# A two-layer decoder step on eight cores: layer 0's gated sums, residual updates and feed-forward products kept in PSUM banks

### What does this kernel compute?

```python
for l in range(DEPTH):                      # two layers, D_MODEL 1024, D_FF 2816
    h = rms_norm(x, g_mix[l]);  z = h @ w_in[l]
    # y_a: gated convolution, y_b: retention, y_c: latent attention
    x = x + (sig(gA)*y_a + sig(gB)*y_b + sig(gC)*y_c) @ w_out[l]
    hf = rms_norm(x, g_ffn[l])
    x = x + (silu(hf @ w_gate[l]) * (hf @ w_up[l])) @ w_down[l]
    pg = sigmoid(rms_norm(x, g_ple[l]) @ w_ple_gate[l])
    x = x + pg * (p[l] @ w_ple_proj[l])
```

### What does the change do?

In layer 0, the intermediate tiles of three places stay in the PSUM bank that TensorE filled, or in a free one:

- The last gated sum multiplies in place in the bank, adds `mix` in the bank, ScalarE copies `s_hi` from the bank, and `s_lo` is made from it one tile later (`mix_split`); that frees the bank. The second gated sum multiplies in place too and adds into `mix`.
- Residuals (`new_x`): the new x is written to `xT` and copied back into the bank; `h_lo` is made from the bank as soon as ScalarE's `h_hi` of that tile is there, and frees the bank. For ple_proj the product with the gate is in place, and `h_lo` is that of layer 1. TensorE's first chunk of the next stage waits for the freed banks in place of `h_low`.
- Feed-forward: up times `rstd` stays in its bank, ScalarE writes the sigmoid to bank 4 or 5, gate times sigmoid goes to `zt`, and the product with up to bank 6 or 7, from where `a_hi` and `a_lo` are made.
- ScalarE waits for `x_kept` per tile; the last `cut_to` of layer 0 goes one block less far.

The diff, cut to its core:

```diff
-                chunks("w_out", range(8), s_, lambda k: pe.wait_ge(mix_low.s, mix_low.at(l, k + 1)))
-                chunks("ffn_in", range(2), h, h_there(1))
+                chunks("w_out", range(8), s_, freed("mla_out"))
+                chunks("ffn_in", range(2), h, freed("w_out"))
...
+                        if w:
+                            act.wait_ge(x_kept.s, x_kept.at(l, (w - 1) * KT + k + 1))
...
+                    if stage == "ffn_in":
+                        out = bank[4 + m // 2 % 2][:, 0:T]
                     sigmoid(out, et[:, m % 4, :], zt[:, m % 4, :]).then_inc(exp_ready.s, 1)
...
-                    copy(s_hi[:, k, :], mix[:, k, :]).then_inc(mix_high.s, 1)
+                    copy(s_hi[:, k, :], bank[(C["mla_out"] + k) % 4][:, 0:T]).then_inc(mix_high.s, 1)
...
-                    act.wait_ge(ffn_a.s, ffn_a.at(l, f + 1))
-                    copy(a_hi[:, f, :], zt[:, 2 * f % 4, :]).then_inc(ffn_high.s, 1)
+                    act.wait_ge(chunk_free.s, C["ffn_in"] + 2 * f + 2)
+                    copy(a_hi[:, f, :], bank[6 + f % 2][:, 0:T]).then_inc(ffn_high.s, 1)
...
-                cut_to(B["ple_proj"] + 2 + AHEAD)
+                cut_to(B["ple_proj"] + 1 + AHEAD)
...
+                def new_x(stage, w, gain, l_next):
+
+                    for m in range(KT):
+                        c = C[stage] + m
+                        z = bank[c % 4][:, 0:T]
+                        v.wait_ge(chunk_ready.s, c + 1)
+                        if w == 3:
+                            tt(z, z, gate[:, m, :], ALU.mult).then_inc(dve_step.s, steps.one())
+                            settled()
+                        tt(xT[:, m, :], z, xT[:, m, :], ALU.add).then_inc(x_kept.s, 1)
+                        v.wait_ge(x_kept.s, x_kept.at(l, (w - 1) * KT + m + 1))
+                        v.tensor_copy(z, xT[:, m, :]).then_inc(dve_step.s, steps.one())
+                        settled()
+                        v.wait_ge(h_high.s, h_high.at(l_next, w % 3 * KT + m + 1))
+                        stt(h_lo[:, m, :], z, col(l_next, gain, m), h_hi[:, m, :].bitcast(F32), ALU.mult, ALU.subtract).then_inc(chunk_free.s, 1)
...
+                def mix_split(m):
+
+                    v.wait_ge(mix_high.s, mix_high.at(l, m + 1))
+                    tt(s_lo[:, m, :], bank[(C["mla_out"] + m) % 4][:, 0:T], s_hi[:, m, :].bitcast(F32), ALU.subtract).then_inc(chunk_free.s, 1)
...
-                        tt(zt[:, m % 4, :], bank[c % 4][:, 0:T], gate[:, m, :], ALU.mult).then_inc(chunk_free.s, 1)
-                        v.wait_ge(chunk_free.s, c + 1)
-                        ins = tt(mix[:, m, :], mix[:, m, :], zt[:, m % 4, :], ALU.add)
...
+                        z = bank[c % 4][:, 0:T]
+                        tt(z, z, gate[:, m, :], ALU.mult).then_inc(dve_step.s, steps.one())
+                        settled()
+                        if not last:
+                            tt(mix[:, m, :], z, mix[:, m, :], ALU.add).then_inc(chunk_free.s, 1)
+                            continue
+                        tt(z, z, mix[:, m, :], ALU.add).then_inc(mix_done.s, 1)
+
+                        if 1 <= m <= 4:
+                            mix_split(m - 1)
...
                 for f in range(FT):
...
+                    g = zt[:, 2 * f % 4, :]
+                    up = C["ffn_in"] + 2 * f + 1
+                    u = bank[up % 4][:, 0:T]
+                    take("ffn_in", 2 * f)
                     if f:
                         low(f - 1)
+                    v.wait_ge(chunk_ready.s, up + 1)
+                    tt(u, u, rstd[:, :], ALU.mult).then_inc(dve_step.s, steps.one())
                     sigmoid_there("ffn_in", f)
-                    tt(zt[:, g % 4, :], zt[:, g % 4, :], et[:, g % 4, :], ALU.mult).then_inc(dve_step.s, steps.one())
+                    tt(g, bank[4 + f % 2][:, 0:T], g, ALU.mult).then_inc(dve_step.s, steps.one())
                     settled()
-                    taken("ffn_in", up)
-                    tt(zt[:, g % 4, :], zt[:, g % 4, :], zt[:, up % 4, :], ALU.mult).then_inc(ffn_a.s, 1)
+                    tt(bank[6 + f % 2][:, 0:T], u, g, ALU.mult).then_inc(chunk_free.s, 1)
                 low(FT - 1)
```

More of the change, by code:

```diff
@@ L657, in wide_layer, with freed @@
                 s_ = (s_hi, s_lo)
-                def h_there(w):
-                    return lambda k: pe.wait_ge(h_low.s, h_low.at(l, w * KT + k + 1))
-                chunks("glu", range(2), h, h_there(0))
+                def freed(stage):
+                    return lambda k: pe.wait_ge(chunk_free.s, C[stage] + k + 1)
+                chunks("glu", range(2), h, lambda k: pe.wait_ge(h_low.s, h_low.at(l, k + 1)))
                 token_sums(l, 0)
@@ L880, in wide_layer @@
                     stream_chunk("ffn_out", m, FT, (a_hi, a_lo), (lambda k: pe.wait_ge(ffn_low.s, ffn_low.at(l, k + 1))) if m == 0 else None)
-                chunks("ple_gate", range(2), h, h_there(2))
+                chunks("ple_gate", range(2), h, freed("ffn_out"))
                 token_sums(l, 2)
@@ L1055, in wide_chunks @@
                         chunk(C[stage] + m, [(B[stage] + m, k * P) for k in range(KT)], h, wait_k=wait_k if m == 0 else None)
[L1058 removed]
+                wide_chunks("k", range(2), lambda k: pe.wait_ge(chunk_free.s, C0[l - 1]["ple_proj"] + k + 1))
                 token_sums(l, 0)
@@ L1932, in gate_take, with gated_sum @@
                     take(stage, m)
-                def gated_sum(stage, done=None, first=False):
+                def mix_split(m):
+                    v.wait_ge(mix_high.s, mix_high.at(l, m + 1))
+                    tt(s_lo[:, m, :], bank[(C["mla_out"] + m) % 4][:, 0:T], s_hi[:, m, :].bitcast(F32), ALU.subtract).then_inc(chunk_free.s, 1)
+                def gated_sum(stage, first=False, last=False):
                     for m in range(KT):
@@ L1942, in gated_sum @@
                             continue
-                        tt(zt[:, m % 4, :], bank[c % 4][:, 0:T], gate[:, m, :], ALU.mult).then_inc(chunk_free.s, 1)
-                        v.wait_ge(chunk_free.s, c + 1)
-                        ins = tt(mix[:, m, :], mix[:, m, :], zt[:, m % 4, :], ALU.add)
[L1946 to L1958, removed]
+                        z = bank[c % 4][:, 0:T]
[7 more added lines that the diff above has]
+                            mix_split(m - 1)
+                    if last:
+                        for m in range(4, KT):
+                            mix_split(m)
+                split_x("g_mix")
                 v.memset(u_ext[:, :, 0:TAPS - 1], 0.0).then_inc(dve_step.s, steps.one())
@@ L2206, in wide_layer @@
                     gate_take("ple_gate", m)
-                for m in range(KT):
-                    c = C["ple_proj"] + m
-                    sigmoid_there("ple_gate", KT - 1)
-                    v.wait_ge(chunk_ready.s, c + 1)
-                    tt(zt[:, m % 4, :], bank[c % 4][:, 0:T], gate[:, m, :], ALU.mult).then_inc(chunk_free.s, 1)
-                    v.wait_ge(chunk_free.s, c + 1)
-                    tt(xT[:, m, :], xT[:, m, :], zt[:, m % 4, :], ALU.add).then_inc(x_there.s, 1)
+                sigmoid_there("ple_gate", KT - 1)
+                new_x("ple_proj", 3, "g_mix", l + 1)
             def sample_query(l, qs):
@@ L2357, in wide_take @@
                     v.wait_ge(chunk_free.s, c + 1)
-                for k in range(KT):
-                    v.wait_ge(h_high.s, h_high.at(l, k + 1))
-                    stt(h_lo[:, k, :], xT[:, k, :], col(l, "g_mix", k), h_hi[:, k, :].bitcast(F32), ALU.mult, ALU.subtract).then_inc(h_low.s, 1)
                 add_squares(l, 0)
```

44 lines of the change are left out of this document (18 added, 26 removed).

### What did one profiled run look like?

One profiled execution on the slowest core, in us unless ns is written; L12 is line 12 of the kernel. 1 busy time (PEld: TensorE's weight loads), 2 busy tenths in 40 slices (PEclk: granted clock), 3 DMA queues, 4 the chain that ended last, 5 costly groups with the idle time before them and its releaser, 6 DMA issues.

```text
span 1243.2 us, 16222 instructions; the slowest of 8 cores (1232.0 to 1243.2 us)
## 1 busy us (share of the span) xinstructions
PE 1004.6 (81%) x6269; PEld 814.6 (66%) x6269; DVE 747.2 (60%) x1040; ACT 603.0 (49%) x1120; POOL 694.4 (56%) x287
## 2 busy tenths in 40 slices
PE   3967765899878799898898998788887798679865
PEld 3966754789855689898888998675444493322232
DVE  4798699354464454477777014944885665636674
ACT  3622335356455555544554547335567345335554
POOL 3764335049610026757777977357884516747576
PEclk9978897899977899899999999799788788789977
DMA  8743330255410014564444574337784406479873
GB/s 288 229 142 102 104 101 18 68 161 182 151 44 1 1 52 162 160 212 158 158 155 160 172 225 153 102 120 244 230 234 136 135 1 204 150 244 323 297 239 121
DMA packets 55957, 190.64 MB, mean 153 GB/s; under 512 B 8390, under 2 KB 11782, under 8 KB 55240
## 3 DMA queue, kind: packets, MB, share of 16 engines
q1 hardware_dynamic: 52808, 183.00, 46.2%
q0 software_dynamic: 288, 4.72, 1.2%
q10 hardware_dynamic: 2784, 1.89, 0.5%
HBM read 186.51 MB, written 3.07 MB: 152 GB/s over the span
## 4 chain that ended last, share of the span: by engine, by line
PE 35%; DVE 23%; ACT 11%; issue 5%; DMA 4%; POOL 2%; ACTq 0%; DVEq 0%
PE bank L601 7%; PE bank L602 7%; PE bank L603 7%; DVE zt L2197 4%; DMA w_raw<-in_stream 4%; ACT w_hi L1307 4%; DVE zt L2194 3%; PE bank L1024 2%; PE bank L1009 2%; POOL w_lo L589 2%; PE bank L1010 2%; DVE x_sel L2376 1%; ACT et L1315 1%; PE bank L958 1%; DVE zl L2323 1%
## 5 line engine op out<-in xcount | busy, mean ns | idle before, releaser
L589 POOL TENSOR_TENSOR w_lo<-w_raw,w_hi 128x1024 fp32r<-128x1024 f32 x281 | 692.2, 2485 | 528.7 <-ACT w_hi L1307 528.3
L1307 ACT ACTIVATE w_hi<-w_raw 128x1024 fp32r<-128x1024 f32 x295 | 306.6, 1051 | 218.0 <-DMA w_raw<-in_stream 110.9
L601 PE MATMUL bank<-h_hi,w_hi 128*128 128x258 f32 x1032 | 307.6, 298 | 69.0 <-DVE zt L1909 24.7
L602 PE MATMUL bank<-h_lo,w_hi 128*128 128x258 f32 x1032 | 300.4, 291 | 0.0
L603 PE MATMUL bank<-h_hi,w_lo 128*128 128x258 f32 x1032 | 299.3, 290 | 0.0
L601 PEld LDWEIGHTS bank<-h_hi,w_hi 128*128 128x128 f32 x1032 | 203.9, 198 | 77.4 <-issue 37.2
L602 PEld LDWEIGHTS bank<-h_lo,w_hi 128*128 128x128 f32 x1032 | 205.1, 199 | 0.2
L603 PEld LDWEIGHTS bank<-h_hi,w_lo 128*128 128x128 f32 x1032 | 204.7, 198 | 0.0
L1925 DVE SCALAR_TENSOR_TENSOR yconv<-u_ext,vecs,yconv 128x256 f32<-128x256 f32 x124 | 107.1, 913 | 0.6
L1909 DVE TENSOR_TENSOR zt<-bank,rstd 128x258 f32<-128x258 f32 x108 | 42.7, 417 | 62.6 <-PE bank L603 57.4
L1009 PE MATMUL bank<-w_hi,h_halves 128*97 128x512 f32 (+1 forms) x113 | 54.3, 481 | 16.7 <-DVE h_halves L2348 10.0
(11 more groups left out here) (441 smaller groups left out, 1916.5 us busy)
## 6 DMA issues: line engine op xcount, KB each, us to landing
w_raw<-in_stream SPq DMA_DIRECT2D x331, 512.0 KB, 4.4
tab<-in_tab SPq DMA_DIRECT2D x1, 1734.0 KB, 23.1
xT<-in_x SPq DMA_DIRECT2D x1, 1032.0 KB, 5.2
uk<-in_uk SPq DMA_DIRECT2D x2, 512.0 KB, 7.5
uv<-in_uv SPq DMA_DIRECT2D x2, 512.0 KB, 9.2
out_ret_p<-ret_stage ACTq DMA_DIRECT2D x2, 512.0 KB, 6.8
uk_t<-in_ukt SPq DMA_DIRECT2D x2, 512.0 KB, 7.3
out_ckv_o<-ckvT ACTq DMA_DIRECT2D x2, 258.0 KB, 4.2
```

The source lines that it names most:

```text
L589: pool.tensor_tensor(w_lo[n % RAW][:, :], w_raw[n % RAW][:, :], w_hi[SPLIT_NO[n] % HIGH][:, :].bitcast(F32), ALU.subtract)\
L601: a = mm(out, w[0], rhs[0], start=first, stop=False)
L602: mm(out, w[0], rhs[1], start=False, stop=False)
L1307: return A(out, in_, ACT.Copy, **kw)
```

### How fast was the old version?

| | before |
|---|---|
| median of 3 runs | 1268.6 us (1267.25 to 1268.8) |
| profiled execution, span of its slowest core | 1243.2 us (all cores 1232.0 to 1243.2) |
| TensorE busy | 1004.6 us, 81% |
| VectorE busy | 747.2 us, 60% |
| GpSimd busy | 694.4 us, 56% |
| ScalarE busy | 603.0 us, 49% |
| chain that ended last: TensorE, VectorE, ScalarE, issue | 35%, 23%, 11%, 5% |

### What happened to the run time?

Run time went down by 2.3%.

The changed kernel ran at a ratio of 0.9769 to the kernel before (95% interval 0.9744 to 0.9795): 1268.6 x 0.9769 is 1239.3 us, against 1237.0 predicted. Its four runs have a median of 1257.66 because two of them fell into a disturbed state of the chip; the ratio leaves those out, and the other two took 1237.08 and 1238.61. So the gain is 29.3 us, by the interval 26.0 to 32.5, where the sum had 31.6. A third gave 0.9872: there the change is worth little more than half. Most of what follows is about that.

The account below looks back on a forecast made before the run. VectorE operations with two SBUF operands, waiting for POOL's products, were taken to bound ffn_in's ring; gains of 6.4 (A), 23.7 (B) and 1.5 (C and D) sum to 31.6, so 1268.6 - 31.6 = 1237 us; range 1228 to 1248.

Parts of the forecast that it names:

- the sum: Predicted total gain over the changed stages: 6.4 + 23.7 + 1.5 = 31.6 us.
- The cause: VectorE operations with both operands in SBUF wait until the POOL product under way has ended; a bank operand escapes that.
- A: Gated sum to w_out's first result: no operation has two SBUF operands any more, gain 6.4 us.
- three matmuls and the drain: Work put behind the last s_lo before w_out's first result: from 500.45 to 501.1.
- B: w_out's first result to ffn_out's last: TensorE becomes the bound, 233.9 to 210.2 us, gain 23.7.
- Rival 1: POOL's round holds ffn_in through waits for w_hi: 5.8 to 6.2 us per turn, up to 10 us lost; chance 0.13.
- C: ple_gate, from ffn_out's last result: 27.0 to 24.9 us, gain 2.1, less 0.6 for TensorE's lower clock level.
- D: ple_proj and the step into layer 1: one serial round of 1.84 us per tile, 14.7 against 14.8, nothing gained.
- rival 2: x_sel slips in front of POOL; its four blocked operations lose 2 us each: 1229; chance 0.08.
- The 25.4 us: Median of the runs, 1268.6, above the profiled execution's span, 1243.2; carried over unchanged.
- Rival 4: Granted clock falls while TensorE is dense from 500 to 711; at 0.81 it costs 49 us: 1286; chance 0.05.
- a mean of 0.87: Granted clock over the 210.2 us of B below which the clock rival decides: 210.2 / (210.2 + 31.6).

Follow-up runs that it names:

- e5_short: Kernel before with POOL's subtraction in ffn_in cut to 64 of 1024 columns, w_hi fed for w_lo there, nothing moved to a bank; 1245.94 us in one run.
- e6_one: Kernel before with only the exponentials' result of ffn_in in a bank, so the first product has a bank operand and the second two SBUF operands; ratio 0.9844.
- e4_after: Whole change, unchanged, measured a second time against the kernel before; ratio 0.9771.
- e0_before: Kernel before, unchanged, profiled once more; 1262.0 us with a longest span of 1260.2.
- e1_ffn: Kernel before with only the exponentials' result and the products of ffn_in in banks; ratio 0.9936.
- e8_after: Whole change, unchanged, measured a third time against the kernel before, on a third chip; ratio 0.9872.
- e9_ffn: Kernel before with only the feed-forward part of the change, again, on the third chip; ratio 0.9924.

### Why was the prediction right, and where it was not?

- **The cause** was right. e5_short takes POOL's product away and leaves the operands, e6_one moves one operand and leaves POOL, and each frees just the operations that it should.
- **A was mis-sized: 6.4 predicted, 4.4 measured.** The step that failed is the one that put "three matmuls and the drain" behind the last s_lo. TensorE in the profile after:

```profile
502.23 0.28 PE L602 MATMUL bank<-s_hi,w_lo 128*128 128x258 f32 x1
504.39 0.39 PE L600 MATMUL bank<-s_hi,w_hi 128*128 128x258 f32 x1 [1.88 <-DVE s_lo L1951]
...
505.24 0.42 PE L602 MATMUL bank<-s_hi,w_lo 128*128 128x258 f32 x1
505.45 0.42 PE L600 MATMUL bank<-s_hi,w_hi 128*128 128x258 f32 x1
```

  w_out's first chunk needs a bank that only the split of the fifth tile (its s_lo) frees, and that split stands with the last four, after all the sums. So the whole chunk of 24 matmuls begins behind the fifth split, and behind the last s_lo, at 505.40 + 0.76 = 506.16, there are 2.9 us and not the 0.65 of three matmuls and a drain. Part of that is the clock: TensorE, after 1.88 us without work, took 0.215 us per matmul from 504.9 to 508.3, where 0.120 was assumed; the stretch from 504 to 508 was granted 0.61, a mean of the two levels, 1.2 GHz (0.5) and 2.4 GHz (1.00). In e4_after the same wait of 1.87 us was followed by matmuls every 0.12 at 1.00; there 1.4 us lie behind the last s_lo, and A took 506.42 - 491.92 = 14.5 us. So A is 0.5 us beyond the predicted 14.0 without the lower level, and where that comes, 1.5 more.
- **B was right: 23.7 and 23.1.** The predicted 210.2 stands against 210.7, and the turn of 5.76 against 5.75, both at the 1.00 that the prediction took. Rival 1 did not come: POOL waits for w_hi still, but in pieces of 0.47 us that its slack covers.
- **C and D: 1.5 and 0.8.** C gave 27.0 - (745.19 - 719.81) = 1.6 of its 2.1, about what was left after the 0.6 taken off for the clock; D's round is 747.13 - 745.19 = 1.94 us per tile and not 1.84, so D loses 0.8 where nothing was predicted. The round trip to ScalarE is 0.1 longer: from the start of h_hi, at 746.12, to that of h_lo, at 746.73, it takes 0.61 where 0.53 was put. x_sel stayed blocked in four of its last seven, 11.43 against 11.44, so rival 2 did not come either.
- **The 25.4 us carried over.** The number of the forecast held, but the reason for this term did not: it was taken for something around the span, and e0_before shows 2 us there. It was the difference between a quick execution and the others. The sum came out because it is a difference of stages: 28.4 us between two executions that both had 1.00 in B, 29.3 between the timed runs. That these agree so well is luck to a part, since the granted clock of the timed runs of the kernel before, stage by stage, is not on record.
- **Rival 4 was half right, and its price was wrong.** What it names is there: in e1_ffn, e8_after and e9_ffn the granted clock in ffn_in (560 to 640 us) is 0.81 to 0.89. The Trainium skill (TensorE: Matmul & The Clock Gate, Part 1) gives 13/16 = 0.81 for its current limit, which is the lowest number of these rows; it tells of it for a whole die, but in e6_one two cores of a die had 0.81 beside two at 1.00, and in the first profile after and in e4_after all eight cores, busy without a break from 515 to 690 us, had 1.00. What trips it here, no run shows. But it was to cost 49 us and end slower than before, and it costs some 13 us of the gain. The first reason is in the price itself, which divided B by the clock. In the rows above a matmul comes every 0.119 us at 1.00 (419 in 50.00) and every 0.133 at 0.81 (1126 in 150.00): 1.11 times as long and not 1.23, so B grew by 22.9 us and not by 49; why so little, no run shows. The second is that the kernel before runs its w_out and ffn_out at that clock as well, B 242.0 us in e0_before; only ffn_in, whose ring left TensorE 0.96 us of slack per turn, hides the clock before and not after. The point from which it decides, a mean of 0.87, rests on the same division and on a kernel before at 1.00, and no chip here paired that with a kernel after at 0.81.

### What carries over to other kernels?

When VectorE's operations of one shape fall into two durations, sort them by operand place and by what POOL does at that moment; moving one operand of the blocked ones into a bank costs 0.02 us each here and frees them, and in a ring of waits one freed operation may already be enough. Removing a wait in front of an engine makes that engine's own rate the bound, so price the gain at each clock that the traces show for it, not only at the best, and by the pitch of the matmuls measured at that clock, not by dividing by it. And follow the blocked partner: what stands behind a freed operation meets the same POOL instruction next, as the rotations did behind x_sel.

### What was not expected of the hardware?

- The same kernel in the same stretch was granted 1.00 on all eight cores in two runs and 0.81 to 0.88 in a third, on another chip; in e6_one two cores of one chip had 0.81 and six 1.00. What decides it no run shows.
- The kernel before hardly shows it: its medians on the four occasions lie between 1262.2 and 1267.9 us, while the kernel after goes from 1236.4 to 1249.5. Here the waits in the longest loop hid the clock (a turn of 6.7 us at 1.00 and at 0.81), and the tuned loop shows it (5.75 and 6.40).
- An operation of VectorE that reads and writes the same bank takes no longer (434 ns) than one that reads one bank and writes another.
